# A decoder layer on eight cores: gathers spread over all attention steps, the output projection without a barrier, and a reordered first stage

### What does this kernel compute?

```python
hn = rmsnorm(x, norm_mix)
q, k, v, u = split(hn @ w_in)                    # 1024 -> 4 x 512
q, k = rope_partial(q), rope_partial(k)
o = diff_attend(q, k, v)                         # 4 heads, two softmax maps a head
#   prompt: 2048 causal positions; sample: 8192 cached positions, K and V rows
#   gathered through page_table from cache_k and cache_v, one query each
o = rmsnorm(o, subln_g) * (1 - lambda_init)
z, hT = ssm_mixer(u, ...)                        # 32 groups, complex diagonal state, GLU
x = x + concat(o, z) @ w_o
a, g = split(rmsnorm(x, norm_ffn) @ w_up)        # 1024 -> 2 x 2816
x = x + (silu(conv_w * a + conv_b) * g) @ w_down # causal, width 3
y = rmsnorm(x, final_norm)
```

### What does the change do?

The gathers and their work are placed at steps spread evenly over all 160 steps of attention, four of keys and four of values ahead instead of three, and the first eight are issued at the end of the state-space stage, from buffers that stand apart from what that stage still uses. The barrier between attention and the output projection is gone: the last parts of attention are cut into pieces and run between the first tiles of the projection, which has six row buffers instead of three, loaded once the last key block has been used. In the entry stage the rows and gmx are loaded first, `w_in` and the rope tables are laid out so that each partition reads one long run, the early key gathers have two buffers instead of four, and the eight input powers are computed two at a time behind positions 0 to 3. In the state-space stage TensorE forms the within-block matrices behind the first two input blocks.

```diff
 def pool_gather_k(g, T, bufs):
+    n = len(bufs)
+    if T >= n:
+        g.pool.wait_ge(g.k_red, T - n + 1)
+    g.pool.indirect_dma_start(out=bufs[T % n][:].rearrange("p a b -> p (a b)"), out_offset=None, in_=g.cache_k,
+                              in_offset=bass.IndirectOffsetOnAxis(ap=g.idx[:, T // 16, T % 16:T % 16 + 1], axis=0)).then_inc(g.k_kt[T % 4], 16)
+
+
+def pool_gather_v(g, T):
     if T >= 4:
-        g.pool.wait_ge(g.k_red, T - 3)
-    g.pool.indirect_dma_start(out=bufs[T % 4][:].rearrange("p a b -> p (a b)"), out_offset=None, in_=g.cache_k,
-                              in_offset=bass.IndirectOffsetOnAxis(ap=g.idx[:, T // 16, T % 16:T % 16 + 1], axis=0)).then_inc(g.k_kt[T % 4], 16)
+        g.pool.wait_ge(g.v_done, T - 3)
+    g.pool.indirect_dma_start(out=g.vb[T % 4][:].rearrange("p a b -> p (a b)"), out_offset=None, in_=g.cache_v,
+                              in_offset=bass.IndirectOffsetOnAxis(ap=g.idx[:, T // 16, T % 16:T % 16 + 1], axis=0)).then_inc(g.v_in[T % 4], 16)
...
         def sp_all():
+            sp_x(0), sp_x(1)
             sp.dma_start(out=gmx[:], in_=AP(g.nmix.tensor, 0, [[0, 128], [1, D]])).then_inc(s_gmx, 16)
-            sp_x(0), sp_x(1), sp_x(2)
+            g.sp_columns()
+            sp_index(g)
+            sp.dma_start(out=g.ropc[:], in_=g.ropec).then_inc(g.s_rope, 16)
+            sp.dma_start(out=g.rops[:], in_=g.ropes).then_inc(g.s_rope, 16)
+            sp_x(2)
+            for t_, k, src in ((bq, 0, g.b_re), (bq, 1, g.b_im), (bs, 0, g.b_im), (bs, 1, g.b_re), (cq, 0, g.c_re), (cq, 1, g.c_im), (cs, 0, g.c_im), (cs, 1, g.c_re)):
+                sp.dma_start(out=t_[:, k], in_=src).then_inc(s_raw, 16)
...
-                if p == 1:
-                    for t_, k, src in ((bq, 0, g.b_re), (bq, 1, g.b_im), (bs, 0, g.b_im), (bs, 1, g.b_re), (cq, 0, g.c_re), (cq, 1, g.c_im), (cs, 0, g.c_im), (cs, 1, g.c_re)):
-                        sp.dma_start(out=t_[:, k], in_=src).then_inc(s_raw, 16)
...
         def pool_w(cb):
-            pool.dma_start(out=winb[:, :, cb * 512:(cb + 1) * 512], in_=g.w_in.rearrange("(k p) n -> p k n", p=128)[:, :, cb * 512:(cb + 1) * 512]).then_inc(s_w[cb], 16)
+            pool.dma_start(out=winb[:, :, cb * 512:(cb + 1) * 512], in_=g.w_in[cb]).then_inc(s_w[cb], 16)
 
         def pool_all():
             pool.memset(half[:], -0.5).then_inc(s_half, 1)
+            pool_w(0)
             pool.wait_ge(s_xt[0], 16)
             pool.wait_ge(s_xt[1], 16)
-            pool_w(0), pool_w(1)
+            pool_w(1)
+
+            pool.memset(bT[0:64, :, :, :, 16:32], 0.0).then_inc(s_bz, 1)
+            pool.memset(bT[64:128, :, :, :, 0:16], 0.0)._wait_ge(s_bz, 1).then_inc(s_bz, 1)
+            pool.wait_ge(s_bz, 2)
...
+            pool_gather_k(g, 0, g.kt_early), pool_gather_k(g, 1, g.kt_early)
...
-                if 1 <= p and p + 2 < N_EARLY:
-                    pool_gather_k(g, p + 2, g.kt_early)
-
-            pool.wait_ge(g.k_red, N_EARLY)
-            pool.wait_ge(s_va, 17)
-            pool.memset(bT[0:64, :, :, :, 16:32], 0.0).then_inc(s_bz, 1)
-            pool.memset(bT[64:128, :, :, :, 0:16], 0.0)._wait_ge(s_bz, 1).then_inc(s_bz, 1)
+                if 2 <= p < N_EARLY:
+                    pool_gather_k(g, p, g.kt_early)
...
         def dve_all():
-            if N_EARLY:
-                dve_index(g)
             dve.wait_ge(s_gmx, 16)
-            dve.wait_ge(g.s_rope, 64)
             dve_xb(0), dve_xb(1)
+            dve_index(g)
             g.dve_columns()
+            dve.wait_ge(g.s_rope, 32)
             for p in range(17):
                 if p + 2 < 17:
                     dve_xb(p + 2)
                 dve_rope(p)
                 if 1 <= p <= N_EARLY:
                     dve_key(g, p - 1, g.kt_early, g.qb_early, g.k_qb, 16)
-                if p == 2:
+                if p == 0:
                     dve.wait_ge(s_raw, 128)
+                    dve.wait_ge(g.s_dc, 4)
                     o = g.own_dve
                     for t_ in (bs[:, 0], cq[:, 1], cs[:]):
                         o.up(dve.tensor_scalar(out=t_, in0=t_, scalar1=-1.0, scalar2=None, op0=ALU.mult))
-            dve.wait_ge(s_xb, 17)
-            dve.wait_ge(g.k_red, N_EARLY)
-            dve.wait_ge(g.s_dc, 4)
-            for k in range(8):
-                dve_power(g, bT, 7 - k, bq, bs, g.fbr[:, k, :], g.fbi[:, k, :], tm, s_bT, k)
-
-        if N_EARLY:
-            g.kt_early = [g.nc.alloc_sbuf_tensor_at("kt_early%d" % j, [128, 4, 512], F32, offset=g.low_at + 8192 * j) for j in range(4)]
-            sp_index(g)
+                if p < 4:
+                    for k in (2 * p, 2 * p + 1):
+                        dve_power(g, bT, 7 - k, bq, bs, g.fbr[:, k, :], g.fbi[:, k, :], tm, s_bT, k)
+
+        g.kt_early = [at("kt_early%d" % j, [128, 4, 512], F32, g.low_at + 8192 * j) for j in range(2)]
...
-            pe_matrices()
+            pe_weights()
+            pe.wait_ge(s_wB, 8)
             pe_samples_in()
             pe.wait_ge(s_u8, 512)
-            pe.wait_ge(s_wB, 8)
-            pe_in(0)
+            pe_in(0), pe_in(1)
+            pe_within()
             for n in range(16):
-                if n < 15:
+                if 1 <= n < 15:
...
+            pool.wait_ge(s_py, 16)
+            pool.wait_ge(s_el, 8)
+            pool.wait_ge(s_h, 16)
+            for T in range(4):
+                pool_gather_v(g, T), pool_gather_k(g, 16 + T, g.kt)
...
-        slot_of = dict(enumerate(ORDER))
+        slot_of = {k * len(STEPS) // len(ORDER): x for k, x in enumerate(ORDER)}
...
-                if T + 3 < 64:
-                    pool_gather_k(g, T + 3, kt_)
+                if T + 4 < 64:
+                    pool_gather_k(g, T + 4, kt_)
             else:
                 if jj == 0 and s_:
                     pool.memset(pdz[:, :, :, s_ - 1], 0.0)._wait_ge(s_v, 16 * s_).then_inc(s_pm, 1)
-                if T + 3 < 64:
-                    pool_gather_v(T + 3)
+                if T + 4 < 64:
+                    pool_gather_v(g, T + 4)
...
+                turned = sum(l + 5 < m for l in last_m)
+                if turned:
+                    pe.wait_ge(s_mx, turned)
...
-            pe_turn(15, ob, 128)
-            pe.wait_ge(s_mx, 16)
-            pe_pick()
-            pe_turn(16, sob, NSC)
+
+        def pe_end(k):
+
+            if k == 0:
+                pe_pick()
+            elif k == 1:
+                pe_turn(15, ob, 128)
+            elif k == 3:
+                pe_turn(16, sob, NSC)
...
+        NX = 6
+        assert mT_at + 4096 <= g.buf_at and g.buf_at + 4096 * NX <= mT_at + 90272
+        xt = [at("oxt%d" % j, [128, D], F32, g.buf_at + 4096 * j) for j in range(NX)]
+        xb = [at("oxb%d" % j, [128, D], BF16, mT_at + 2048 * j) for j in range(2)]
...
+            sp.wait_ge(g.k_red, 64)
+            for i in range(NX):
+                load(i)
             for i, (c0, n) in enumerate(TILES):
-                if i < 15:
-                    load(i + 2)
                 sp.wait_ge(s_x, i + 1)
-                sp.dma_start(out=g.xscr[c0:c0 + n, :], in_=xt[i % 3][:n, :]).then_inc(s_st[i % 3], 16)
+                sp.dma_start(out=g.xscr[c0:c0 + n, :], in_=xt[i % NX][:n, :]).then_inc(s_st[i % NX][0], 16)
+                if NX <= i + 4 < 17:
+                    load(i + 4)
...
         def pe_mix():
             pe.wait_ge(s_wob, 128)
             for i in range(19):
                 if i < 17:
                     c0, n = TILES[i]
+                    if i in (0, 12, 16):
+                        pe.wait_ge(g.mix_done, 15 + (i + 3) // 9)
+                    if i == 1:
+                        pe.wait_ge(g.sums_out, 48)
                     if i >= 2:
                         pe.wait_ge(s_x, i - 1)
                     for hf in range(2):
                         for kc in range(8):
                             m = pe.matmul(px[i % 2][:n, hf, :], lhsT=mixT[:, kc, c0:c0 + n], rhs=wob[:, kc, hf * 512:(hf + 1) * 512], start=(kc == 0), stop=(kc == 7))
                     m.then_inc(s_px, 1)
+                g.pe_end(i)
...
-        g.w_in = din("w_in", [D, DPROJ])
+        g.w_in = din("w_in", [4, 128, 8, 512])
         g.nmix = din("nmix", [1, D])
-        g.ropec = din("ropec", [NCOL, 8])
-        g.ropes = din("ropes", [NCOL, 8])
+        g.ropec = din("ropec", [128, 17, 8])
+        g.ropes = din("ropes", [128, 17, 8])
```

More of the change, by code:

```diff
@@ L82, in sample_setup @@
     g.k_in, g.k_idx, g.k_qscr, g.k_qb, g.k_prod, g.k_red = (g.sem("k_" + k) for k in ("in", "idx", "qscr", "qb", "prod", "red"))
+    g.v_in, g.v_done = [g.sem("v_in%d" % j) for j in range(4)], g.sem("v_done")
     g.k_kt = [g.sem("k_kt%d" % j) for j in range(4)]
@@ L159, in entry_stage @@
         bq, bs, cq, cs = g.raws = [at("raw_" + n_, [128, 2, 16, 16], F32, g.top_at + 2048 * k) for k, n_ in enumerate(("bq", "bs", "cq", "cs"))]
-        tm = [at("tm%d" % j, [128, 2, 16, 16], F32, gmx_at + 2048 * j) for j in range(2)]
```

(111 more changed lines are left out.)

42 lines of the change are left out of this document (16 added, 26 removed).

### What did one profiled run look like?

One profiled execution on the slowest core, in us unless ns is written; L12 is line 12 of the kernel. 1 busy time (PEld: TensorE's weight loads), 2 busy tenths in 40 slices (PEclk: granted clock), 3 DMA queues, 4 the chain that ended last, 5 costly groups with the idle time before them and its releaser, 6 DMA issues.

```text
span 1497.7 us, 18305 instructions; the slowest of 8 cores (1482.2 to 1497.7 us)
## 1 busy us (share of the span) xinstructions
PE 1055.2 (70%) x6114; PEld 522.7 (35%) x6152; DVE 889.3 (59%) x1258; ACT 548.0 (37%) x1115; POOL 357.1 (24%) x344
## 2 busy tenths in 40 slices
PE   1698933333446656566676637679999999999998
PEld 0244422221113222233224413334545454544443
DVE  3488896996458878799612115556666666632222
ACT  2366623321324334344348703223333333321111
POOL 1333232676235545565220000000010000000000
PEclk9899965555757776776689859989999999999999
DMA  7977514022399999999890045522244223013331
GB/s 128 254 224 242 200 39 102 0 57 62 43 216 256 254 239 259 248 251 255 170 153 1 1 99 172 174 95 50 50 74 76 50 50 63 1 59 113 112 113 57
DMA packets 68834, 189.58 MB, mean 127 GB/s; under 512 B 14548, under 2 KB 29396, under 8 KB 60552
## 3 DMA queue, kind: packets, MB, share of 16 engines
q0 software_dynamic: 30656, 124.79, 37.4%
q1 hardware_dynamic: 38088, 63.62, 13.7%
HBM read 216.49 MB, written 29.62 MB: 164 GB/s over the span
## 4 chain that ended last, share of the span: by engine, by line
PE 35%; DMA 27%; DVE 17%; issue 9%; ACT 5%; POOL 4%; SPq 2%; POOLq 1%; DVEq 0%; ACTq 0%
DMA s_kt<-cache_k,s_idx 15%; PE opx L1505 11%; PE opx L1432 9%; PE opx L1427 6%; DMA xscr<-oxt 5%; PE fpa L1427 3%; DMA xt<-xp 3%; DVE s_sc L121 2%; DMA s_vb<-cache_v,s_idx 2%; DVE s_kt L120 2%; ACT eE L1182 1%; DMA winb<-w_in 1%; DMA bufT<-sconv 1%; PE psS L1120 1%; ACT cbuf L1443 1%
## 5 line engine op out<-in xcount | busy, mean ns | idle before, releaser
L1182 ACT ACTIVATE eE<-psS 128x512 bf16<-128x512 f32 (+3 forms) x320 | 153.1, 532 | 129.2 <-PE psS L1126 62.2
L1432 PE MATMUL opx<-hn2T,wup 128*128 128x410 bf16 (+1 forms) x880 | 171.8, 337 | 13.7 <-DVE mT L1472 8.5
L1098 PE MATMUL s_pso<-s_vb,s_pdz 128*16 128x512 bf16 x256 | 92.1, 498 | 105.2 <-DMA s_vb<-cache_v,s_idx 96.7
L1505 PE MATMUL opx<-wdb,mT 128*128 128x512 bf16 (+1 forms) x733 | 162.4, 382 | 3.4 <-DVE mT L1472 2.7
L120 DVE TENSOR_TENSOR s_kt<-s_kt,s_qbc 128x2048 f32<-128x2048 f32 x48 | 109.9, 2289 | 48.4 <-DMA s_kt<-cache_k,s_idx 45.7
L1427 PE MATMUL opx<-hn2T,wup 128*128 128x412 bf16 (+1 forms) x592 | 116.7, 339 | 0.0
L1432 PEld LDWEIGHTS opx<-hn2T,wup 128*128 128x128 bf16 x880 | 79.7, 97 | 98.8 <-issue 44.7
L1138 PE MATMUL psO<-vA,eE 128*128 128x129 bf16 x1088 | 113.3, 258 | 0.4 <-ACT eE L1182 0.2
L1120 PE MATMUL psS<-qkT 64*128 64x512 bf16 (+3 forms) x320 | 70.6, 433 | 60.6 <-ACT eE L1182 42.9
L121 DVE TENSOR_REDUCE s_sc<-s_kt 128x32 f32<-128x2048 f32 x48 | 109.7, 2286 | 1.6
L1039 POOL DMA_INDIRECT s_vb<-cache_v,s_idx x64 | 87.7, 1371 | 86.7 <-PE s_pso L1098 69.2
(11 more groups left out here) (278 smaller groups left out, 1763.4 us busy)
## 6 DMA issues: line engine op xcount, KB each, us to landing
wup<-w_up POOLq DMA_DIRECT2D x22, 512.0 KB, 8.6
xt<-xp SPq DMA_DIRECT2D x16, 512.0 KB, 7.8
oxt<-xp SPq DMA_DIRECT2D x16, 512.0 KB, 4.5
xscr<-oxt SPq DMA_DIRECT2D x16, 512.0 KB, 5.3
dxt<-xscr SPq DMA_DIRECT2D x16, 512.0 KB, 3.3
o_yp<-dxt SPq DMA_DIRECT2D x16, 512.0 KB, 2.6
wdb<-w_down POOLq DMA_DIRECT2D x22, 256.0 KB, 11.0
winb<-w_in POOLq DMA_DIRECT2D x4, 1024.0 KB, 13.1
```

Source lines behind the costliest of these rows:

```text
L1098: m = pe.matmul(pso[:, :], lhsT=pdz[:, jj * 4 + t4].rearrange("p h s -> p (h s)"), rhs=vb_[T % 4][:, t4, :], start=(T == 0 and t4 == 0), s ...
L1182: act.activation(out=eE[i % 4][:, qlo:512], in_=psS[i % 3][:, qlo:512], func=AF.Exp, scale=0.125)._wait_ge(s_qk, i + 1).then_inc(s_ex, 1)
L1432: m = pe.matmul(pg[x % 2][:, :nb], lhsT=wup[1][w % 2][:, kc, k * 128:(k + 1) * 128], rhs=hn2T[:, kc, 2 + c0:2 + c0 + nb], start=(kc == 0), ...
L1505: m = pe.matmul(px[i % 2][:n, hf, :], lhsT=mT[:, fc, c0:c0 + n], rhs=wdb[:, fc, hf * 512:(hf + 1) * 512], start=(fc == 0), stop=(fc == NFC ...
```

### How long did it take before?

| what | us |
|---|---|
| median of 3 runs | 1498.47 |
| lowest, highest | 1496.1, 1572.95 |
| profiled execution, its own time | 1499.31 |
| its span, slowest core | 1497.7 |
| spans of the 8 cores | 1482.2 to 1497.7 |
| granted clock of the 8 cores | 0.834 to 0.843 |
| TensorE matmul busy | 1055.2 (70%) |
| VectorE busy | 889.3 (59%) |
| ScalarE busy | 548.0 (37%) |
| GpSimd busy | 357.1 (24%) |

### What was predicted before the run?

The prediction took data movement, the gather stream, to bound the middle of the kernel. Its sum was 1498 - 85 (attention) - 40 (projection) - 28 (first stage) = 1345 us, range 1310 to 1395.

### Faster or slower?

Change in run time: -7.1%.

The changed kernel takes 1390.05 us (median of 4 runs, 1388.79 to 1391.14), the kernel before 1497.28 us in runs on the same chip (1496.1 us without its run of 1572.95 us). The ratio is 0.9291, with a 95% interval of 0.927 to 0.9311. The profiled execution spans 1388.9 us on its slowest core, 108.8 us less than before.

What follows compares the result with a forecast made beforehand.

Steps and rivals of the forecast that it cites:

- The attention term: Attention: the gather stream stays 378 us, the 81 us behind it go under it, perhaps 15 us of first gather hidden; gain 85 us.
- the two parts that it names: Attention: 81 us of steps behind the gathers go under the stream; perhaps 15 us of the first key gather are hidden.
- to allow 350 us for that chain: Attention: TensorE needs 281 us of busy time for both parts; with its waits 350 us, just under the gather stream.
- The early issue of the first gathers: End of state-space stage: eight gathers issued early hide perhaps 15 us of the 29 us the first key gather took.
- The first stage: Entry: input powers, alone for 23 us, move into VectorE's waits; longer runs, earlier rows help, two key buffers cost; gain 28 us.
- The slower case that the forecast feared: First stage and attention: two early buffers cost 96 us, half clock 80 us over the allowance; about 1521 us, slower chance 0.01.
- The projection term: Output projection: six buffers and no barrier, 4.4 us a tile instead of 5.8; 131 us become some 90; gain 40 us.

Runs made afterwards that it cites:

- run 32: Not a run label: 32 us is a time; the profiled run meant is the changed kernel with the barrier behind attention put back, 1419.5 us.

### Why the time came out inside the range, and which steps of the prediction failed

The forecast was 1345 us with a range of 1310 to 1395; measured were 1390.05 us. The direction held and the time lies at the slow end of the range. The gain was 106 us and not 153.

**The main cause of the gain is two things of like size.** Placing the samples' work over all 160 attention steps shortened the loop of the steps from 421 to 364 us (median of the cores). Done alone in the kernel before, it took 55 us off; undone alone in the changed kernel, it put 51 us back. The other is the way from the end of that loop to the first up projection, 138 to 78 us. With the barrier behind attention put back alone the kernel took 1419.5 us, 29 us more; by the stages of its profiled run 32 us of that way were lost again and 28 us stayed gained. In the changed kernel the store of a tile has left the chain and a projection tile costs 3.9 us instead of 5.8; that this is the work of the six row buffers was read from the trace and not tried alone.

**The attention term was near, its reason was not.** The forecast took 85 us off the span from 402 us to the end of attention: the gather stream of 378 us would set the time, the chain of the steps would fit under it with 350 us, and 15 us of the first gather would be hidden. (The two parts that it names, 81 and 15 us, add to 96; where the other 11 went it does not say.) From the barrier to the end of the steps the slowest core went from 459 to 381 us, 78 us less. But the stream does not set it any more. With every second gather of values left out, the DMA share of the loop fell from 0.93 to 0.67 and the loop from 363.5 to 359.5 us only. Spread, the loop reached its own chain of engines, which happens to be about as long as the gathers need; gathered rows under way hold 7% of it, where they held 60% in the kernel before, and VectorE's scoring of keys 34%. The failed step was to allow 350 us for that chain from 281 us of TensorE work: it measured 360 us. VectorE works 286 of the 381 us and serves the prompt's softmax and the samples' keys in one order; that it sets the pace is read from the chain, as no run took work off it. The two limits lie close together. With the spread done alone in the kernel before, gathered rows still held 29% of a loop of 364 us, and with the first gathers issued behind the state-space stage the loop took 373 us at a DMA share of 0.97. The 81 us without gathers could not vanish whole for this reason: of the loop's time, the last 68 us without gathers went, and the part ahead of them grew by 10 when the spread was done alone.

**The early issue of the first gathers was forecast to hide 15 us; it hid 17 and cost 23.** The cost is the step that failed: the sum had it at zero. Eight gathers went out at 364 to 373 us, just ahead of a read of a few sample rows that the state-space stage needs. That read took 20 us to land instead of 2.5, and the stage grew by 19 us. With six gathers ahead of it (every second gather of values left out) the read took 16.5 us, and with none 2.0. With the gathers moved behind the stage alone, the stage took 23 us less, the way to the first prompt product and the loop together 17 more, and the kernel 1385.0 us, 5 us less than the changed one, at the edge of what the runs separate. DMAs started from different engines "will ultimately run on the same 16 DMA engines and interleave with each other", says the Trainium skill (DMA: Bandwidth & Descriptors, Issuing engines are not separate DMA queues); the 20 us against 2.5 agree.

**The first stage was forecast to give 28 us and gave 5 (0 on the slowest core).** The forecast held that the eight input powers, 23 us of VectorE work, would fall into VectorE's waits. In the kernel before VectorE did wait 26 us between 40 and 100 us. But most of the powers came where it had little to wait for: from 60 to 100 us it works 33.5 of 40 us without them. There each pair, 6 us of work, stood ahead of the normalisation of a later row tile. With the powers back at their old place the last row tile was normalised 19 us earlier, the powers stood alone for 23 us behind it, and the kernel took 1393.5 us, the same within its uncertainty.

**The slower case that the forecast feared did not come.** It put 96 us on two key buffers instead of four; VectorE waited 4 to 8 us for gathered keys in the first stage of the changed kernel. And it feared half the clock in the denser attention; the granted clock there was 0.80.

**The projection term was forecast at 40 us and gave 48** on the slowest core (131 to 83 us), or 59 counted by the median from the end of the loop. The 4.4 us a tile of the forecast were 3.9 where the tiles ran freely; one row load that took 16 us to land, beside the first 2 MB of up-projection weights, took some back.

Summed on the slowest core: 78 + 48 + 0 - 16 = 110 us, against 108.8 us of the two spans, where the 16 us are the later start of the attention stage. Against the forecast of 153 us attention is 7 short, the first stage 28 and the state-space stage 16, and the projection 8 over. So the sum missed by 45 us, where the range allowed 50 on that side. The two largest shortfalls, 28 and 16 us, came from causes that the forecast had not named, and the surplus of the projection made up for a part of them: that the time lies inside the range is in part luck.

### What carries over to other kernels?

When work that is bound by transfers is spread over more steps, compare the gain with the chain of the new, denser step over all engines, and not with the busy time of one of them: here that chain took 360 us where TensorE had 253 us to do. Work moved to where an engine "waits" is only free if the waits lie in the very positions that get it: here 23 us of work cost 19. And before large transfers are issued early, look which small transfer still has to land behind them: here 17 us were hidden and 23 paid.

### What did the runs show of the hardware that was not expected?

GpSimd's power of a 128x4 tile took 1.03 us in the median of the kernel before and 3.00 us in the kernel after, with the same operands. On the slowest core of either kernel it is long, 3.0 us, exactly where VectorE had begun a multiplication of two SBUF tiles 0.17 to 0.18 us before it: 2 of 17 times before and 10 of 17 after. Two places, the first in the kernel before, the second in the kernel after (start us, us, engine, line):

```profile
703.35 1.04 POOL L1209 TENSOR_TENSOR ass<-ass,ahalf 128x4 f32<-128x4 f32 x1 [4.59 <-DVE ass L1214]
703.38 2.30 DVE L120 TENSOR_TENSOR s_kt<-s_kt,s_qbc 128x2048 f32<-128x2048 f32 x1
```

```profile
677.26 2.29 DVE L129 TENSOR_TENSOR s_kt<-s_kt,s_qbc 128x2048 f32<-128x2048 f32 x1
677.44 3.00 POOL L1240 TENSOR_TENSOR ass<-ass,ahalf 128x4 f32<-128x4 f32 x1 [1.50 <-DVE ass L1245]
```

Where GpSimd starts 0.03 us ahead, it takes 1.04 us; where it starts 0.18 us behind, it ends 0.9 us after VectorE's multiplication. The Trainium skill (SBUF — State Buffer, SBUF: two separate sides) tells of a pair of ports that the two engines share and that one of them holds for its whole instruction, also where VectorE reads two SBUF inputs and GpSimd reads SBUF; the rows agree with that. Beside VectorE's reduction, which reads one SBUF tile and had begun 0.8 us before it, the power took 1.05 us (in the changed kernel with the samples' work at the first 112 steps). In the spread loop this power is 7.8% of the chain, and it stands between a head's squares and its scaling. Ten of them took 2 us more than alone, so by an estimate from these rows the spread bought up to 20 us of new waits in the loop; no run took them out.
